# Stick-breaking attention: later key blocks summed by VectorE before the product with ones

## Chip, cores and metric

The kernel runs on one NeuronCore of a Trainium2 chip. The metric is the device time of one execution in microseconds (us); the median of three executions of the kernel before is 3760.9 us (3751.8 to 3766.9). Everything is float32 in and out.

## What is computed

The program is two blocks of a network over 512 tokens of width 1024. The second block has two layers, and each has a token mixer with 16 heads: six dilated, four differential and six stick-breaking ones. The change is in the last kind. With head width 64 and 512 queries against 512 keys it is

```
z        = q @ k.T                               # per head, q scaled by 1/8
log_fail = where(s < t, log_sigmoid(-z), 0)      # t query, s key
after    = reverse_cumsum(log_fail, keys) - log_fail
w        = where(s < t, exp(log_sigmoid(z) + after), 0)
out      = w @ v
```

So a weight is exp(z minus the sum of softplus(z) over this key and all later keys before the query).

## The kernel before

Five instruction streams (TensorE, VectorE, ScalarE, GpSimd and the DMA issuer) are written by hand as stages. An engine enters a stage only when all engines have finished the one before. Inside a stage, `l.did(...)` adds one to the engine's own semaphore, `past(...)` names a point reached by another engine, and `l.own()` is a wait for the engine's own earlier results.

The stage `mix{l}stick` (functions `st_pe`, `st_act`, `st_dve`, lines 2938 to 3049) handles six heads one after the other, in each of the two layers. Scores stand transposed: keys on the 128 partitions, queries along the free axis. Key block s (0 to 3) needs only the queries from 128·s on, so a head has 512 + 384 + 256 + 128 = 1280 columns; the table `where` packs them as block 0 in columns 0 to 511, block 1 in 512 to 895, block 3 in 896 to 1023 and block 2 in 1024 to 1279. Two heads alternate in PSUM (three banks each) and in the buffers `sp` and `wt`.

A head goes through these steps:

- TensorE `z` (L2946): four products, 1280 columns. For head 2 and later it waits until the scores of the head two before have been read (`clamped`).
- ScalarE L2994: softplus of the 1280 columns into `sp`, behind a table load.
- VectorE L3022 (`mask`): two instructions that zero the part above the diagonal in the four diagonal blocks.
- TensorE `after_sums` (L2958): on top of z in PSUM it adds, for each key block s, the product of block s with a triangular matrix of minus ones, and for every later block j its product with a full matrix of minus ones. That is ten products, with 1280 columns on the triangular matrix and 1280 on the full one.
- VectorE L3046: minimum with zero, PSUM into `wt`. ScalarE L3003: exp, behind a table load. VectorE L3022: mask again.
- TensorE `values` (L2971): four products of 1280 columns in all, and ScalarE L3015 copies the result out.

The order on TensorE is z(0), z(1), then for each head i: after_sums(i), values(i-1), z(i+2). On VectorE it is, for each i: mask of sp(i), minimum of head i-1, mask of wt(i-1). On ScalarE: softplus of i, exp of i-1, copy of i-2. At i = 4 and 5 the streams of ScalarE (L292) and VectorE (L295) also take two pieces of preparation for the next stage (rounding a part of `w_out` and of the mixer's output to a high and a low half). In VectorE's stream these two come between the mask of sp(5) and the minimum of head 4. At i = 0 VectorE also has L3038 and at i = 4 L3027, parts of the differential heads' norm. The stage that follows is the output projection (L3067 to L3069).

Of the kernel before, what the change touches and what calls it, by code (L numbers as in the profile page):

```python
# [18 lines left out]
ALU = mybir.AluOpType  # L19
# [3 lines left out]
P = 128  # L23
D = 1024
KD = D // P
T, TC = 512, 256
NT, NTC = T // P, TC // P
# [72 lines left out]
class Marks:  # L100
# [5 lines left out]
    def past(self, *key):  # L106

        lane, n = self.known.get(key, ("pe", 0))
        assert not self.final or key in self.known, key
        return self.sems[lane], n  # L110
# [25 lines left out]
def build(nc, a, out, known, final, upto, debug):  # L136
# [3 lines left out]
    with ctx:  # L140
# [21 lines left out]
        banks = ctx.enter_context(nc.psum_tensor("banks", [P, 8, 512], F32))  # L162
        used = [0]

        def shaped(ap, shape):
            if len(shape) > 1:
                names = " ".join("abcde"[:len(shape)])
                ap = ap.rearrange(f"p ({names}) -> p {names}", **{k: v for k, v in zip("abcde", shape)})
            return ap

        def region(off, *shape):

            n = int(np.prod(shape))
            if off < RING_WORDS:
                assert off + n <= RING_WORDS, (off, shape)
                return shaped(ring[:, off:off + n], shape)
            assert off + n <= ARENA, (off, shape)
            return shaped(arena[:, off - RING_WORDS:off - RING_WORDS + n], shape)
# [25 lines left out]
        past = marks.past  # L204
        V, S, TE, G = nc.vector, nc.scalar, nc.tensor, nc.gpsimd
# [4 lines left out]
        def program(l_):  # L210
# [226 lines left out]
            m = base.branch()  # L437
# [8 lines left out]
            m = base.branch()  # L446
# [149 lines left out]
            m = base.branch()  # L596
# [66 lines left out]
            for c0 in (0, 256, 512):  # L663
                u, hi, lo, n = unit(c0, 256)
# [6 lines left out]
            for j in range(NRW):  # L671
                u, hi, lo, n = unit(768 + j * P, P)
# [1715 lines left out]
            def part_five():  # L2388
# [8 lines left out]
                sbk = rest.take(3, P)  # L2397
# [424 lines left out]
                def mixer(l_, behind):  # L2822
# [7 lines left out]
                    extra = m5.at  # L2830
# [14 lines left out]
                    for u, (c0, width) in enumerate(unit_cols):  # L2845
                        n = ws[c0 // 512][0]
# [11 lines left out]
                    for c0 in sorted(list(fm) + list(tm)):  # L2858
                        n, w = ws[c0 // 512]
                        u, lo, hi = unit_of[c0]  # L2860
                        if c0 in fm:
                            i = fm[c0]
# [55 lines left out]
                    rs2 = region(y_at_ + 2 * T, 2, T)  # L2918
                    sp = region(extra, 2, 1280)
                    wt = region(hT_at + 1536, 2, 1280)  # L2920
                    nb = nm + "stick"
                    where = {0: (0, 0, 0), 1: (1, 0, 512), 3: (1, 384, 896), 2: (2, 0, 1024)}
                    flat = lambda i: banks[:, 3 * (i % 2):3 * (i % 2) + 3, :].rearrange("p a b -> p (a b)")[:, 0:1280]
# [7 lines left out]
                    for u in range(KD // 2):  # L2931
                        n = wos[u // 2][0]
# [5 lines left out]
                    def st_pe(l):  # L2938
                        def z(i):

                            if i >= 2:
                                l.wait_ge(*past(nb, "clamped", i - 2))
                            for s_ in (0, 1, 3, 2):
                                b, c, _ = where[s_]
                                n = T - s_ * P
                                ins = TE.matmul(banks[:, 3 * (i % 2) + b, c:c + n], qk[rows_of(i), 13 + i // 2, s_ * P:(s_ + 1) * P],  # L2946
                                                qk[rows_of(i), 10 + i // 2, s_ * P:T], start=(s_ != 3), stop=True, skip_group_check=(s_ == 3))
                            l.did(ins.then_inc(l.sem, 1), nb, "z", i)

                        def after_sums(i):  # L2950

                            l.wait_ge(*past(nb, "sp", i))
                            for s_ in (0, 1, 3, 2):
                                b, c, _ = where[s_]
                                n = T - s_ * P
                                for j in range(s_, NT):
                                    oj = where[j][2]
                                    ins = TE.matmul(banks[:, 3 * (i % 2) + b, c + (j - s_) * P:c + n], sbk[:, 0 if j == s_ else 1, :],  # L2958
                                                    sp[:, i % 2, oj:oj + T - j * P], start=False, stop=(j == NT - 1), skip_group_check=True)
                            l.did(ins.then_inc(l.sem, 1), nb, "zc", i)  # L2960

                        def values(h):
                            po = half(h)
                            l.wait_ge(*past(nb, "w", h))
                            if h >= 2:
                                l.wait_ge(*past(nb, "o", h - 2))
                            else:
                                l.wait_ge(*past(nb, "sub_var"))
                            for j in range(NT):
                                oj = where[j][2]  # L2970
                                ins = TE.matmul(banks[po:po + HD, 6 + h % 2, j * P:T], vt[:, j, 640 + h * HD:640 + (h + 1) * HD],  # L2971
                                                wt[:, h % 2, oj:oj + T - j * P], start=(j == 0), stop=(j == NT - 1))
                            l.did(ins.then_inc(l.sem, 1), nb, "pv", h)
                        z(0)
                        l.wait_ge(*past(nb, "squares"))
                        for k in range(2):
                            ins = TE.matmul(banks[:, 6 + k, :], ones2, sq2[:, k, :], start=True, stop=True)
                        l.did(ins.then_inc(l.sem, 1), nb, "sub_sums")
                        z(1)
                        for i in range(6):  # L2980
                            after_sums(i)
                            if i:
                                values(i - 1)
                            if i + 2 < 6:
                                z(i + 2)
                        values(5)
# [30 lines left out]
                    def st_dve(l):  # L3017
                        def mask(buf):

                            for v in (buf[:, 0:1024].rearrange("p (a n) -> p a n", a=2)[:, :, 0:P],  # L3020
                                      buf[:, 896:1152].rearrange("p (a n) -> p a n", a=2)):
                                l.did(V.tensor_tensor(v, v, sbk[:, 2, :].unsqueeze(1).to_broadcast([P, 2, P]), ALU.mult).then_inc(l.sem, 1))  # L3022
                        l.did(V.tensor_tensor(sq2, mixT[:, 3:5, :], mixT[:, 3:5, :], ALU.mult).then_inc(l.sem, 1), nb, "squares")
                        for i in range(7):
                            if i == 4:
                                l.wait_ge(*past(nb, "sub_sd"))
                                l.did(V.scalar_tensor_tensor(out=mixT[:, 3:5, :], in0=mixT[:, 3:5, :], scalar=gcols[:, 96 + l_:97 + l_],  # L3027
                                                             in1=rs2, op0=ALU.mult, op1=ALU.mult).then_inc(l.sem, 1))
                            if i < 6:
                                l.wait_ge(*past(nb, "ln", i))  # L3030
                                mask(sp[:, i % 2, :])
                                l.name_last(nb, "sp", i)
                            if i == 5:
                                split(l, on, 0, w_units[0], KD)
                                split(l, on + "m", 0, m_units[0], KD)
                            if i == 0:
                                l.wait_ge(*past(nb, "sub_sums"))
                                l.did(V.tensor_scalar(sq2, banks[:, 6:8, :], 1.0 / HD, NORM_EPS, ALU.mult, ALU.add).then_inc(l.sem, 1),  # L3038
                                      nb, "sub_var")
                            if i >= 1:  # L3040

                                h = i - 1
                                l.wait_ge(*past(nb, "zc", h))
                                if h >= 2:
                                    l.wait_ge(*past(nb, "pv", h - 2))
                                l.did(V.tensor_scalar(wt[:, h % 2, :], flat(h), 0.0, None, ALU.min).then_inc(l.sem, 1), nb, "clamped", h)  # L3046
                                l.wait_ge(*past(nb, "exp", h))
                                mask(wt[:, h % 2, :])
                                l.name_last(nb, "w", h)
                    stage(nb, pe=st_pe, act=st_act, dve=st_dve)  # L3050


# [65 lines left out]
            if me.name == "sp":  # L3118
# [8 lines left out]
                for name in debug or ():  # L3127
                    v = views[name]
# [58 lines left out]
```

## Time and profile before

| | |
|---|---|
| median of three executions | 3760.9 us |
| profiled execution | 3745.1 us |
| span of its instructions | 3743.3 us |
| mean granted TensorE clock | 0.935 |
| TensorE matmul busy | 3360.8 us, 90% |
| VectorE busy | 1483.1 us, 40% |
| ScalarE busy | 1065.6 us, 28% |
| stick stage, layer 0 / layer 1 | starts at 2113.2 / 3243.1 us, ends near 2177.4 / 3307.4 us |

Busy time is that of the hardware's own records. A float32 product is recorded as two matmul and two weight-load instructions, so ten products of a head are twenty records. PE is TensorE's matmul part, PEld its weight loads, DVE VectorE, ACT ScalarE. In the timeline a row gives start, length, engine, line and how many instructions were merged; the bracket is the idle time of the engine before it and what ended that. The length of a merged matmul row runs to the end of the last matmul in the pipeline, some 0.1 us after the next matmul may start. In this stage the two layers run alike within some 0.1 us.

### The profile page before, as it was taken

How to read it: one execution, taken by the hardware profiler on the slowest of the kernel's cores; microseconds unless marked ns; L12 is line 12 of the kernel's file. 1: busy time of each engine (PE TensorE's matmuls, PEld its weight loads, DVE VectorE, ACT ScalarE, POOL GpSimd, SP SyncE). 2: the span in 40 equal slices, each digit the busy share in tenths (PEclk: the TensorE clock that was granted, in tenths of full speed). 3: DMA queues.
4: the chain of work that ended last, by engine and by line, in shares of the span. 5: the costliest groups of instructions: out<-in, count | busy, mean ns of one | idle time of the engine just before them, and what ended most of it. 6: DMA issues, size and time to landing. Idle time of an engine off the chain costs nothing. (4 is left out here: it accounts for less than half of the span.)

```text
span 3743.3 us, 53089 instructions
## 1 busy us (share of the span) xinstructions
PE 3360.8 (90%) x23548; PEld 2516.5 (67%) x23548; DVE 1483.1 (40%) x2077; ACT 1065.6 (28%) x1663; POOL 166.7 (4%) x167
## 2 busy tenths in 40 slices
PE   6988778887988786999998889999999998789999
PEld 5856667774543333887786468877887787468877
DVE  3345655556111115333424543334333434453333
ACT  3225433321100002222323542224222323552222
POOL 0002222121000000000000000000000000000000
PEclk8989898987989997999999699999999999799999
DMA  6140000013699996222311032223232221032221
GB/s 240 46 154 1 2 3 3 13 68 147 274 373 421 421 421 221 90 90 90 106 69 57 1 101 90 90 90 108 83 102 90 75 100 57 1 101 85 95 90 40
DMA packets 173984, 441.01 MB, mean 118 GB/s; under 512 B 5954, under 2 KB 97852, under 8 KB 149180
## 3 DMA queue, kind: packets, MB, share of 16 engines
q1 hardware_dynamic: 173756, 437.61, 31.5%
q8 instruction: 187, 3.06, 0.3%
q14 instruction: 41, 0.34, 0.0%
HBM read 435.49 MB, written 2.10 MB: 117 GB/s over the span
## 5 line engine op out<-in xcount | busy, mean ns | idle before, releaser
L333 PE MATMUL banks<-mix_r,ring_r 128*128 128x512 f32 x1776 | 701.8, 395 | 0.0
L333 PE MATMUL banks<-mix_r,ffn_r 128*128 128x512 f32 x1664 | 665.8, 400 | 10.9 <-ACT mix_r L2483 4.7
L333 PE MATMUL banks<-h_r,ffn_r 128*128 128x512 f32 x1664 | 651.7, 392 | 0.0
L295 DVE TENSOR_TENSOR ring_r<-ring,ffn_r 128x2048 fp32r<-128x2048 f32 (+2 forms) x168 | 357.4, 2127 | 230.8 <-ACT ffn_r L292 230.8
L292 ACT ACTIVATE ffn_r<-ring 128x2048 fp32r<-128x2048 f32 (+2 forms) x168 | 299.7, 1784 | 479.8 <-PE banks L333 473.3
L2211 PE MATMUL banks<-ring,arena 128*64 128x512 f32 x1024 | 357.3, 623 | 51.1 <-DMA arena<-in_exp_w_up 19.1
L333 PEld LDWEIGHTS banks<-mix_r,ring_r 128*128 128x128 f32 x1776 | 335.8, 189 | 83.4
L333 PEld LDWEIGHTS banks<-mix_r,ffn_r 128*128 128x128 f32 x1664 | 315.4, 190 | 80.2 <-issue 13.1
L333 PEld LDWEIGHTS banks<-h_r,ffn_r 128*128 128x128 f32 x1664 | 315.2, 189 | 73.5
L2793 PE MATMUL banks<-ring_r,ffn_r 128*128 128x512 f32 x704 | 279.2, 397 | 0.0
L2792 PE MATMUL banks<-ffn_r 128*128 128x512 f32 x640 | 253.6, 396 | 4.7 <-DVE arena L2743 4.7
L2211 PEld LDWEIGHTS banks<-ring,arena 128*64 128x64 f32 x1024 | 113.4, 143 | 207.6 <-issue 192.7
L2794 PE MATMUL banks<-ffn_r 128*128 128x512 f32 x640 | 251.6, 393 | 0.0
L2211 PE MATMUL banks<-arena 128*64 128x512 f32 x512 | 237.5, 619 | 10.4 <-DMA ring<-in_exp_w_down 5.1
L2743 DVE TENSOR_TENSOR arena<-banks,arena 128x512 f32<-128x512 f32 x88 | 60.9, 692 | 348.6 <-PE banks L333 348.2
L2793 PEld LDWEIGHTS banks<-ring_r,ffn_r 128*128 128x128 f32 x704 | 132.1, 188 | 30.0
L2735 ACT ACTIVATE arena<-banks 128x512 f32<-128x512 f32 x88 | 52.6, 598 | 343.2 <-PE banks L333 343.2
L295 DVE TENSOR_TENSOR ffn_r<-arena,ffn_r 128x1024 fp32r<-128x1024 f32 x44 | 53.9, 1225 | 233.9 <-ACT ffn_r L292 233.9
L2792 PEld LDWEIGHTS banks<-ffn_r 128*128 128x128 f32 x640 | 120.3, 188 | 35.6 <-issue 6.3
L2794 PEld LDWEIGHTS banks<-ffn_r 128*128 128x128 f32 x640 | 120.2, 188 | 29.1
L2739 DVE TENSOR_TENSOR arena<-banks,arena 128x512 f32<-128x512 f32 x88 | 60.9, 692 | 194.6 <-ACT arena L2735 194.6
L292 ACT ACTIVATE ffn_r<-arena 128x1024 fp32r<-128x1024 f32 x44 | 46.6, 1059 | 280.0 <-PE banks L2794 266.8
(431 smaller groups left out, 4996.1 us busy)
## 6 DMA issues: line engine op xcount, KB each, us to landing
ring<-in_exp_w_up SPq DMA_DIRECT2D x24, 2048.0 KB, 16.3
ring<-in_exp_w_down SPq DMA_DIRECT2D x23, 2048.0 KB, 21.3
ring<-in_w_ffn_gate SPq DMA_DIRECT2D x44, 1024.0 KB, 5.4
ring<-in_w_ffn_up SPq DMA_DIRECT2D x44, 1024.0 KB, 8.0
ring<-in_w_ffn_down SPq DMA_DIRECT2D x20, 2048.0 KB, 7.7
ring<-in_w_in SPq DMA_DIRECT2D x17, 2048.0 KB, 8.3
ring<-in_exp_w_gate SPq DMA_DIRECT2D x17, 2048.0 KB, 17.6
arena<-in_exp_w_gate SPq DMA_DIRECT2D x15, 2048.0 KB, 18.6
```

Source lines behind the costliest of these rows:

```text
L292: l.did(S.activation(hi, x_, ACT.Copy).then_inc(l.sem, 1), name, "hi", v)
L295: l.did(V.tensor_tensor(lo, x_, hi, ALU.subtract).then_inc(l.sem, 1), name, "lo", v)
L333: ins = TE.matmul(m[1](bank), m[2], m[3], start=m[4], stop=m[5])
L2211: ins = TE.matmul(banks[64 * e:64 * e + 64, b0 + hf, :], lhs(kk, e), w[:, k, hf * 512:(hf + 1) * 512], start=(kk == 0), stop=(kk == KD - 1))
L2735: l.did(S.activation(hid[:, f, :], bank, ACT.Sigmoid).then_inc(l.sem, 1), nm, "sig", f)
L2739: l.did(V.tensor_tensor(hid[:, f, :], bank, hid[:, f, :], ALU.mult).then_inc(l.sem, 1))
L2743: l.did(V.tensor_tensor(hid[:, f, :], bank, hid[:, f, :], ALU.mult).then_inc(l.sem, 1))
L2792: TE.matmul(bank, h_hi, w_hi[:, c, ns], start=(f == 0), stop=False)
L2793: TE.matmul(bank, h_hi, w_lo[:, c, ns], start=False, stop=False)
L2794: ins = TE.matmul(bank, h_lo, w_hi[:, c, ns], start=False, stop=(f == NF - 1))
```

## The change

For three groups of later key blocks VectorE now adds the blocks first (they all meet the same matrix), and TensorE multiplies the sum once. Written as (queries of block q): for key block 1 the blocks 2 and 3 are summed at q3 (`after3`); for key block 0 the blocks 1 and 2 are summed at q2, and 1, 2 and 3 at q3 (`after2`). Products with the full matrix fall from 1280 to 768 columns per head and from six to five in number; the ones with the triangular matrix stay.

```diff
+ after3, after2 = region(extra + 2560, 2, P), region(extra + 2560 + 2 * P, 2, 2 * P)
 def after_sums(i):
     l.wait_ge(*past(nb, "sp", i))
+    from_ = lambda j, m: sp[:, i % 2, where[j][2]:where[j][2] + m * P]
+    later = {3: [], 2: [(1, from_(3, 1))], 1: [(1, from_(2, 1)), (2, after3[:, i % 2, :])],
+             0: [(1, from_(1, 1)), (2, after2[:, i % 2, :])]}
     for s_ in (0, 1, 3, 2):
         b, c, _ = where[s_]
         n = T - s_ * P
-        for j in range(s_, NT):
-            oj = where[j][2]
-            ins = TE.matmul(banks[:, 3 * (i % 2) + b, c + (j - s_) * P:c + n], sbk[:, 0 if j == s_ else 1, :],
-                            sp[:, i % 2, oj:oj + T - j * P], start=False, stop=(j == NT - 1), skip_group_check=True)
+        ins = TE.matmul(banks[:, 3 * (i % 2) + b, c:c + n], sbk[:, 0, :], from_(s_, NT - s_),
+                        start=False, stop=(s_ == 3), skip_group_check=True)
+        if s_ == 0:
+            l.wait_ge(*past(nb, "sums", i))
+        for m, rest_ in later[s_]:
+            ins = TE.matmul(banks[:, 3 * (i % 2) + b, c + m * P:c + m * P + rest_.shape[1]], sbk[:, 1, :], rest_,
+                            start=False, stop=(m == later[s_][-1][0]), skip_group_check=True)
     l.did(ins.then_inc(l.sem, 1), nb, "zc", i)
 # st_dve, after mask(sp[:, i % 2, :]) and its name:
+ if i >= 2:
+     l.wait_ge(*past(nb, "zc", i - 2))
+ l.wait_ge(*l.own())
+ two, v = after2[:, i % 2, :], sp[:, i % 2, :]
+ l.did(V.tensor_tensor(after3[:, i % 2, :], v[:, 1152:1280], v[:, 896:1024], ALU.add).then_inc(l.sem, 1))
+ l.did(V.tensor_tensor(two[:, 0:P], v[:, 640:768], v[:, 1024:1152], ALU.add).then_inc(l.sem, 1))
+ l.wait_ge(*l.own())
+ l.did(V.tensor_tensor(two[:, P:2 * P], v[:, 768:896], after3[:, i % 2, :], ALU.add).then_inc(l.sem, 1), nb, "sums", i)
```

## Rows read from the trace of the kernel before

**Rows 1.** The page: span, and busy time, share of span and instructions.

```profile
span 3743.3 us, 53089 instructions
PE 3360.8 (90%) x23548; PEld 2516.5 (67%) x23548; DVE 1483.1 (40%) x2077; ACT 1065.6 (28%) x1663; POOL 166.7 (4%) x167
```

**Rows 2.** Groups by line, whole trace: busy us, mean ns | idle before.

```profile
L2958 PE MATMUL banks<-arena 128*128 128x256 f32 (+3 forms) x240 | 60.3, 410 | 0.0
```

**Rows 3.** Timeline, layer 0, one steady head: start us, us, engine, line.

```profile
2145.37 2.37 PE L2971 MATMUL banks<-arena 128*64 128x512 f32 x8
2145.48 1.49 DVE L3046 TENSOR_SCALAR arena<-banks 128x1280 f32<-128x1280 f32 x1 [2.50 <-PE banks L2958]
2147.01 1.27 ACT L3003 ACTIVATE arena<-arena 128x1280 f32<-128x1280 f32 x1 [3.52 <-DVE arena L3046]
2147.67 2.42 PE L2946 MATMUL banks<-arena 64*128 64x512 f32 x8
2148.91 1.28 ACT L2994 ACT_TABLE_LOAD   x1
2150.02 4.60 PE L2958 MATMUL banks<-arena 128*128 128x512 f32 x20
2150.20 1.24 ACT L2994 ACTIVATE arena<-banks 128x1280 f32<-128x1280 f32 x1
2151.47 0.76 DVE L3022 TENSOR_TENSOR arena<-arena 128x256 f32<-128x256 f32 x2 [1.21 <-ACT arena L2994]
2154.66 1.49 DVE L3046 TENSOR_SCALAR arena<-banks 128x1280 f32<-128x1280 f32 x1 [2.42 <-PE banks L2958]
```

**Rows 4.** Timeline, layer 0, from the fifth head's sums to the last values.

```profile
2159.20 4.60 PE L2958 MATMUL banks<-arena 128*128 128x512 f32 x20
2163.27 0.76 DVE L3022 TENSOR_TENSOR arena<-arena 128x256 f32<-128x256 f32 x2 [5.02 <-ACT arena L2994]
2163.95 2.28 DVE L295 TENSOR_TENSOR ring_r<-ring,ffn_r 128x2048 fp32r<-128x2048 f32 x1
2166.03 4.60 PE L2958 MATMUL banks<-arena 128*128 128x512 f32 x20
2166.15 1.22 DVE L295 TENSOR_TENSOR mix_r<-arena,h_r 128x1024 fp32r<-128x1024 f32 x1
2167.28 1.48 DVE L3046 TENSOR_SCALAR arena<-banks 128x1280 f32<-128x1280 f32 x1
2168.80 1.27 ACT L3003 ACTIVATE arena<-arena 128x1280 f32<-128x1280 f32 x1 [4.27 <-DVE arena L3046]
2170.11 0.76 DVE L3022 TENSOR_TENSOR arena<-arena 128x256 f32<-128x256 f32 x2 [1.34 <-ACT arena L3003]
2170.92 2.37 PE L2971 MATMUL banks<-arena 128*64 128x512 f32 x8 [0.28 <-DVE arena L3022]
2174.42 2.37 PE L2971 MATMUL banks<-arena 128*64 128x512 f32 x8 [1.13 <-DVE arena L3022]
```

**Rows 5.** Timeline of VectorE elsewhere: pairs of 128x128, and a dependent instruction.

```profile
235.50 0.48 DVE L944 TENSOR_TENSOR arena<-arena 128x128 f32<-128x128 f32 x2
236.01 0.69 DVE L948 TENSOR_TENSOR arena<-arena 128x512 f32<-128x512 f32 x1
239.24 0.48 DVE L953 TENSOR_TENSOR arena<-arena 128x128 f32<-128x128 f32 x2
```

**Rows 6.** Timeline of PE in both layers where the clock is low.

```profile
2125.99 3.17 PE L2946 MATMUL banks<-arena 64*128 64x512 f32 x8 [1.58 <-DVE arena L3046]
2129.09 7.17 PE L2958 MATMUL banks<-arena 128*128 128x512 f32 x20
...
3259.06 7.10 PE L2958 MATMUL banks<-arena 128*128 128x512 f32 x20
```

**Rows 7.** Stretches, layer 0: length; busy PE, PEld, DVE, ACT, POOL; granted clock; DMA.

```profile
2127.60:2134.20 6.60, 6.60 (x15) 3.75 (x14) 1.19 (x4) 5.88 (x6) 0.00 (x0) 0.50 0.00 0
2173.20:2174.40 1.20, 0.09 (x1) 0.00 (x0) 0.76 (x2) 0.96 (x2) 0.00 (x0) 1.00 0.00 0
```

## Prediction

> **What bounds the kernel now.** I read the page first: TensorE is busy 90% of the 3743.3 us span [rows 1], so work taken off TensorE can show. How much of it this change can reach is read from the groups by line: the products it touches (L2958) are busy 60.3 us in both layers together [rows 2], 1.6% of the span. Cutting them by a fifth (2560 to 2048 columns a head) can give at most about 12 us. That ceiling is below what a measurement of this kernel can tell from no change (0.5%, 18.8 us); the rest of the work is to say how much of the 12 us survives.
>
> For that the timeline of the stage is read, first in a steady head [rows 3]. TensorE starts values at 2145.37, z at 2147.67, the sums at 2150.02, and the next head's sums at 2159.20 [rows 4]. So values take 2.30 us, z 2.35, and the sums 9.18 - 4.65 = 4.53 us; TensorE has no gap, it is the bound here. The other loop runs through VectorE and ScalarE: minimum (starts 2145.48), exp, copy, table load, softplus, mask (2151.47 + 0.76 = 2152.23). That is 6.75 us, and the next minimum waits another 2.42 us, for TensorE's sums. 2.42 us is the cover that the added VectorE work has in a steady head.
>
> At the end of the stage the roles change [rows 4]. The mask of sp(5) is at 2163.27, then VectorE has the two pieces for the next stage (2.28 and 1.22 us), and only then the minimum of head 4, at 2167.28. The sums of head 4 had ended at about 2159.20 + 4.53 = 2163.73. From the mask of sp(5) on, VectorE's order decides: minimum, exp 2168.80, mask 2170.11, values 2170.92 after 0.28 us of idle TensorE, and the last values at 2174.42 after 1.13 us idle. TensorE is not the bound there.
>
> **The change part by part.**
>
> *Fewer columns.* Per head 512 of 2560 columns go and one of ten products. By columns the sums lose 4.53 × 512/2560 = 0.91 us; by instructions alone (18 records for 20) 0.45 us. The 512, 384, 256 and 128 wide products are 1, 2, 3 and 4 before and 1, 1, 2 and 5 after, so the short ones grow by one. z does 1280 columns in 2.35 us and the sums do 2560 in 4.53, so a column costs about the same in both mixtures: I take 0.90.
>
> *Where this counts.* The sums of heads 0 to 3 lie on the bounding path: head 0's end releases the minimum of head 0 and z(2), those of 1 to 3 are in TensorE's gapless run. That is 4 × 0.90 = 3.6 us a layer. In head 1 the clock is at half [rows 6], where a fifth of 7.17 us is 1.4; but the half-clock stretch has its own length (the granted clock is 0.50 from 2127.6 to 2134.2 [rows 7]), and work taken from it is replaced by other work at half clock, so I count 0.90 there too. The sums of head 4 end 3.55 us before VectorE comes to them, and those of head 5 end at 2166.03 + 4.53 = 2170.56 while VectorE is on the mask of wt(4) until 2170.87: both gains are worth nothing.
>
> *Three additions per head.* They are 128×128 float32. Two back to back take 0.48 us, and an instruction that depends on them starts 0.03 us after (235.50 + 0.48 to 236.01) [rows 5]. Wait 0.03 + pair 0.48 + wait 0.03 + one 0.28 (0.48 less the 0.20 by which the second follows the first) = 0.82 us. The bounds are 0.6 (three at a spacing of 0.20, waits free) and 1.3 us (three like the 0.42 us of a masked 128×256: the two masks take 0.76 of it, spaced by 0.34).
>
> The Trainium skill (VectorE: DVE Perf Modes, Terms) says a pipeline flush follows every op and the next can't issue before it is through. By that the three would not overlap and cost about 0.1 us more; the trace shows 0.48 for a pair, so there is some overlap, and I use the trace.
>
> *Their place in steady heads.* VectorE's slack of 2.42 falls to 2.42 - 0.90 - 0.82 = 0.70 us: still TensorE-bound, nothing lost. Queued behind the additions are the minimum of the head before, and behind that ScalarE's exp. The wait for zc(i-2) costs nothing: VectorE passed the same point before the minimum of head i-2. For head 0 the additions push L3038 by 0.82 us, covered by the wait for the second softplus.
>
> *TensorE's new wait.* It stands behind the first triangular product (512 columns, 4.53 × 512/2560 = 0.9 us). The additions end 0.82 us after the mask, so even head 0, whose mask is done only as the sums begin, isn't held. In head 5 the mask ends at 2164.03, the additions at 2164.85, and the sums come over a microsecond later. No cost.
>
> *Their place at the end.* Here there is no cover: the additions of head 5 stand before the two pieces and the minimum of head 4. That chain moves 0.82 us later, once a layer.
>
> Sum per layer: -3.6 + 0.82 = -2.8 us; for two layers -5.6 us.
>
> *The clock.* The gap of 1.58 us ahead of z(2) is followed in both layers by a fall: the sums take 7.17 and 7.10 us where others take 4.60 [rows 6], and the clock stands at 0.50 (1.2 GHz) [rows 7]. The extra is 0.75 us in z and 2.57 in the sums, 3.3 us. The gap of 1.13 us near the end is not followed by one [rows 7]. The change makes a new gap: the sums of head 5 now end 0.90 earlier relative to the start and the values of head 4 come 0.82 later, and the sums start earlier by what head 4 saves. So 0.28 becomes 0.28 + 0.90 + 0.90 + 0.82 = 2.9 us, longer than the one that was followed by a fall. I expect a fall there. It can cost from nothing to 3.4 us (half of a 6.8 us stretch), and about 1 us hides in the gap before the last values; I take 1.5 us a layer, 3.0 in all. The Trainium skill (TensorE: Matmul & The Clock Gate, Why this matters for your kernels) warns only of gaps well above the 1.58 us seen here; by that neither gap should be followed by a fall, the trace disagrees for the first, and the new one would be free.
>
> Result: -5.6 + 3.0 = -2.6 us. Against the profiled execution's own 3745.1 us that is 3742.5. The median of the three shown is 3760.9, 15.8 us above it, so single executions of one program differ by more than the effect; on the median, 3760.9 - 2.6 = 3758.3.
>
> **Rivals.**
>
> 1. *The early fall goes.* The gap ahead of z(2) keeps its 1.58 us but comes 0.9 us earlier relative to the work before it, and a gap of 1.13 us was followed by no fall. For it: these two gaps are near each other in size. Against: both layers had the fall. Gain 2 × 3.3 more: -2.6 - 6.6 = -9.2, 3752 on the median.
> 2. *The new gap is free of a fall.* -5.6 us, 3755.
> 3. *Slower: the gap near the end is followed by a full half-clock stretch.* Place: values of heads 4 and 5 and the first products of the next stage, all of which TensorE then bounds. Price 3.4 us a layer, nothing hidden. It decides from 2.8 us a layer on. -5.6 + 6.8 = +1.2 us, 3762.
> 4. *VectorE becomes the bound in every head.* It needs additions above 2.42 - 0.90 = 1.5 us. At the upper bound of 1.3 it doesn't, unless ScalarE's table load slips too. If the additions took 2 us: 0.5 us in about four heads a layer, and 2 us at the end: -3.6 + 2.0 + 2.0 = +0.4 a layer, +0.8 in all, 3762.
> 5. *The change doesn't cut TensorE's time by columns* (0.45 a head): -1.8 + 0.8 + 1.5 = +0.5 a layer, +1, 3762.
>
> **Chances.** Forecast 0.45, rival 1 0.2, rival 2 0.12, rival 3 0.13, rivals 4 and 5 0.05 each. All of them lie within 10 us of the old median; the three executions before spread over 15 us, and this spread, not the mechanism, sets most of the range: 3745 to 3768. More than 18.8 us either way would need a cause that no row shows or unlike executions: 0.04 faster, 0.03 slower, 0.93 within.
>
> **What would show it.** The sums should show 18 records and about 3.7 us a head instead of 4.60, and steady heads a period of about 8.3 us for 9.18. VectorE should show two 128×128 additions, then one, within 0.8 us of the mask, and a minimum in the steady head that still waits for TensorE, about 0.7 us. No wait of TensorE on the additions. At the end the gap before the values of head 4 should be near 2.9 us, with the clock low after it. If the stage (64.2 us from the first z to the end) shortens by more than 4 us in a layer, the early fall has gone; if it isn't shorter, the clock at the end took the gain. Wrong would be: a period that stays above 9 us, or a time outside the range with the stage's length as forecast.

## The result, and the profile after

The changed kernel takes 3736.3 us (median of 12 executions, 3729.0 to 3746.1) and the kernel before, measured beside it, 3752.9 us (12 executions, 3745.4 to 3766.9): a ratio of 0.9949, interval 0.9934 to 0.9964. That is 0.5% faster, about what was called the least that a measurement can tell, where 0.07% was forecast, and the time is below the stated range. Later comparisons, each beside the kernel before on one chip, gave 0.9976 (0.9959 to 0.9993) and 0.9973 (0.9954 to 0.9993). The first difference is the largest of the three.

The page of the changed kernel begins:

```profile
span 3738.6 us, 53085 instructions
PE 3350.3 (90%) x23524; PEld 2509.2 (67%) x23524; DVE 1492.9 (40%) x2113; ACT 1065.3 (28%) x1663; POOL 167.5 (4%) x167
```

Against [rows 1] TensorE has 24 records less (two for each of twelve heads) and VectorE 36 instructions more (three for each). The groups by line show the sums as two lines now, triangular and full matrix; they answer to [rows 2]:

```profile
L2960 PE MATMUL banks<-arena 128*128 128x512 f32 (+3 forms) x96 | 35.1, 469 | 0.0
L2965 PE MATMUL banks<-arena 128*128 128x128 f32 (+1 forms) x120 | 23.1, 309 | 0.0
```

Their sum, 58.2 us, is hardly below the 60.3 of before. Busy time misleads here, because the records overlap: in the rows below the first sums end at 2158.36 + 1.13 = 2159.49 and the next start at 2159.32. With many short records more of the time is counted twice. The starts tell the cost. This is a steady head of the changed kernel in layer 0, the answer to [rows 3]:

```profile
2156.00 2.42 PE L2947 MATMUL banks<-arena 64*128 64x512 f32 x8
2158.36 1.13 PE L2960 MATMUL banks<-arena 128*128 128x512 f32 x2
2159.32 0.82 PE L2965 MATMUL banks<-arena 128*128 128x128 f32 x4
2159.97 0.81 PE L2960 MATMUL banks<-arena 128*128 128x384 f32 x2
2160.62 0.61 PE L2965 MATMUL banks<-arena 128*128 128x128 f32 x4
2161.06 0.82 PE L2960 MATMUL banks<-arena 128*128 128x128 f32 x4
2161.72 0.38 PE L2965 MATMUL banks<-arena 128*128 128x128 f32 x2
2162.03 2.37 PE L2978 MATMUL banks<-arena 128*64 128x512 f32 x8
```

The sums run from 2158.36 to 2162.03: 3.67 us for 4.53. No idle time stands before L2965, so TensorE doesn't wait for the additions. VectorE's minimum in the steady head before this one still waits for TensorE, 0.65 us where about 0.7 was forecast:

```profile
2153.81 1.49 DVE L3061 TENSOR_SCALAR arena<-banks 128x1280 f32<-128x1280 f32 x1 [0.65 <-PE banks L2965]
```

The end of the same stage, the answer to [rows 4]:

```profile
2162.42 0.76 DVE L3029 TENSOR_TENSOR arena<-arena 128x256 f32<-128x256 f32 x2 [5.01 <-ACT arena L3001]
2163.28 0.29 DVE L3044 TENSOR_TENSOR arena<-arena 128x128 f32<-128x128 f32 x1
2163.49 0.28 DVE L3045 TENSOR_TENSOR arena<-arena 128x128 f32<-128x128 f32 x1
2163.81 0.29 DVE L3047 TENSOR_TENSOR arena<-arena 128x128 f32<-128x128 f32 x1
2164.02 2.28 DVE L295 TENSOR_TENSOR ring_r<-ring,ffn_r 128x2048 fp32r<-128x2048 f32 x1
...
2170.99 2.37 PE L2978 MATMUL banks<-arena 128*64 128x512 f32 x8 [2.91 <-DVE arena L3029]
...
2174.49 2.37 PE L2978 MATMUL banks<-arena 128*64 128x512 f32 x8 [1.13 <-DVE arena L3029]
```

From the mask to the first piece is 1.60 us where it was 0.68: the three additions cost 0.92 us. The gap before the values of head 4 is 2.91 us, 0.28 before. The products behind it take 2.37 us as ever: no fall of the clock follows. The answer to [rows 6 and 7] is where the forecast failed. The timeline of TensorE around the early gap, and then three stretches (length; busy PE, PEld, DVE, ACT, POOL; granted clock; DMA):

```profile
2129.38 2.46 PE L2947 MATMUL banks<-arena 64*128 64x512 f32 x8 [1.58 <-DVE arena L3061]
2131.77 2.07 PE L2960 MATMUL banks<-arena 128*128 128x512 f32 x2
2133.64 1.49 PE L2965 MATMUL banks<-arena 128*128 128x128 f32 x4
```

```profile
2129.38:2131.60 2.22, 2.22 (x8) 1.26 (x8) 0.76 (x2) 2.20 (x2) 0.00 (x0) 1.00 0.00 0
2131.80:2135.00 3.20, 3.20 (x8) 1.99 (x8) 1.55 (x5) 3.16 (x4) 0.00 (x0) 0.50 0.02 5
2135.20:2177.50 42.30, 37.62 (x156) 22.15 (x154) 20.25 (x33) 26.52 (x25) 0.00 (x0) 1.00 0.00 0
```

The gap is still 1.58 us and the clock still falls to 0.50, but it is back after 3.4 us where it took 6.8.

Measured from the first z of the stage, layer 0, in us:

| | before | changed | moved in this part |
|---|---|---|---|
| z(2) starts (head 0's sums) | 12.78 | 11.92 | -0.86 |
| z(3) starts (head 1's sums, clock at half) | 25.28 | 21.89 | -2.53 |
| z(5) starts (heads 2 and 3) | 43.64 | 38.54 | -1.71 |
| values of head 4 start | 57.71 | 53.53 | +0.92 |
| output projection starts | 64.30 | 60.13 | +0.01 |

The stage is 4.17 us shorter, and 4.18 in layer 1 (64.31 to 60.13): 8.4 us. Outside, the profiled pair differs the other way: the first z of layer 0 starts at 2113.21 before and at 2117.46 after, in code that is the same. From one stage to the next (1065.6 and 1066.2 us) and from the second to the end (435.9 and 434.7) this pair agrees within about 1 us; another trace of the changed kernel has 1062.6 us from one stage to the next, so these stretches scatter too.

### The profile page after: what moved, and what is told of

It reads as the page before. It is cut to its first block and busy times, and to the rows that moved or that the text cites. A ratio compares the mean times of both kernels' runs of the same rounds, so it can differ in the third digit from the quotient of the medians.

```text
span 3738.6 us, 53085 instructions
## 1 busy us (share of the span) xinstructions
PE 3350.3 (90%) x23524; PEld 2509.2 (67%) x23524; DVE 1492.9 (40%) x2113; ACT 1065.3 (28%) x1663; POOL 167.5 (4%) x167
## 5 line engine op out<-in xcount | busy, mean ns | idle before, releaser
L333 PEld LDWEIGHTS banks<-mix_r,ffn_r 128*128 128x128 f32 x1664 | 315.7, 190 | 80.0 <-issue 12.8
```

What stands on the lines that cost most here:

```text
L333: ins = TE.matmul(m[1](bank), m[2], m[3], start=m[4], stop=m[5])
```

## Experiments

In all of them "the stage" is the time from the first z to the first product of the output projection, read from the timeline of TensorE, in both layers.

**Is it the stage alone? (copies of both kernels)** No edit.

> The kernel before, unchanged, as a second copy. Measured so far: 12 executions of it with a median of 3752.9 us and 12 of the changed kernel with 3736.3, 16.6 us apart, while the stick-breaking stage in the two traces is shorter by 4.2 us in each layer, 8.4 in all. Theory A (only the stage, the rest is scatter between executions): this copy agrees with the kernel before within 5 us, and its stage takes 64.3 us in each layer again. Rival B (one kernel differs elsewhere): the copy has the time of the kernel before, but stretches outside the stage are longer than in the changed kernel in every trace.

> The changed kernel, unchanged. Theory A (only the stage): on the same chip it is 8 to 9 us faster than the kernel before. Rival B (something outside the stage too): 15 to 18 us faster again, and its trace has stretches outside the stage shorter than those of the copy of the kernel before by 8 us. For the stage itself: 60.1 us a layer, half-clock stretch 3.4 us where it was 6.8, no fall after the 2.9 us gap near the end.

> The changed kernel once more, beside the others on the same chip. If the first comparison's 16.6 us was scatter, it is 8 to 9 us faster than the kernel before here, with a stage of 60.1 us; rival: 16 us again.

Measured: the copy of the kernel before 3749.5 us beside 3746.9 for the original, ratio 1.0011 (0.9997 to 1.0024), stages 64.29 and 64.30 us. The copy of the changed kernel 0.9976, stages 60.12 and 60.17; once more 0.9973, stages 60.13 and 60.18. The kernel before ran 113 times in all, with a median of 3748.0 us and a spread from 3732.7 to 3766.9; the changed one 34 times, median 3736.9. The difference of the means is 11.0 us (ratio 0.9971, interval 0.9964 to 0.9978 by resampling; these were not all on one chip).

What follows: 8.4 us is what the traces show, and the two later comparisons agree with it. The interval of the first one (0.9934 to 0.9964, some 14 to 25 us) leaves it out. About half of its 16.6 us has no place in the traces and did not come again, so it is taken for scatter; that is argued, not shown. The 3760.9 us on which the forecast stood was 12.9 us above the median of all 113. The traces say where most of the scatter is made: the first z of layer 0 starts anywhere from 2103.3 to 2129.1 us in the fourteen traces of this study, all of it in code that no kernel changes, while the stage of one kernel repeats to 0.1 us (in one kernel below it doesn't, and the text says why). Of the 2.6 us between 8.4 and 11.0 no trace shows a place; the interval just reaches 8.4. Without the first comparison the means of the other executions (101 and 22) are 9.7 us apart, interval 6.0 to 13.2.

**The two halves of the change, alone.** In one the additions are left out, the buffers filled once:

```diff
+                        l.did(V.memset(region(extra + 2560, 768), 0.0).then_inc(l.sem, 1))
                         for i in range(7):
...
                                 l.name_last(nb, "sp", i)
-                                if i >= 2:
-                                    l.wait_ge(*past(nb, "zc", i - 2))
-                                l.wait_ge(*l.own())
-                                two, v = after2[:, i % 2, :], sp[:, i % 2, :]
-                                l.did(V.tensor_tensor(after3[:, i % 2, :], v[:, 1152:1280], v[:, 896:1024], ALU.add).then_inc(l.sem, 1))
...
-                                if s_ == 0:
-                                    l.wait_ge(*past(nb, "sums", i))
```

> The changed kernel without VectorE's additions: the two summed buffers are filled once with zeros before the loop and TensorE multiplies those, so the sums over later blocks are left out; TensorE's products have the same shapes. My theory: the additions cost 0.82 us once a layer, at the end, where VectorE's order decides, and nothing in the steady heads: 1.6 us less than the changed kernel, stage 59.3 us. Rival: the additions are hidden nowhere or everywhere: 0.8 us in each of five heads, 8 us less in all, or no difference.

Measured: stage 59.20 us in both layers, 0.93 less than the changed kernel; the gap before the values of head 4 is 1.99 us for 2.91. The time, 0.9973 of before, can't tell it from the changed kernel; the stage can.

In the other the three additions and their waits are put into the kernel before, unused:

> The kernel before with the three additions per head made on VectorE and not used; TensorE keeps its ten products. My theory: +0.8 us a layer at the end, stage 65.1 us, 1.6 us slower than the kernel before. If something outside the stage (rival B: what is in VectorE's stream or the additional instructions) makes the changed kernel faster, this one is faster too, by some 8 us less 1.6.

Measured: stage 65.23 and 65.21 us, 0.92 more than before; ratio 1.0007 (0.9992 to 1.0022). The two sides give the same price, once a layer, at the end. In the steady heads the additions cost nothing, with either TensorE program. Nothing in them makes the kernel faster elsewhere.

**What decides the end of the stage.** VectorE's two pieces move ahead of the last mask, first in the changed kernel and then in the kernel before:

```diff
+                            if i == 5:
+                                split(l, on, 0, w_units[0], KD)
+                                split(l, on + "m", 0, m_units[0], KD)
                             if i < 6:
                                 l.wait_ge(*past(nb, "ln", i))
                                 mask(sp[:, i % 2, :])
...
-                            if i == 5:
-                                split(l, on, 0, w_units[0], KD)
-                                split(l, on + "m", 0, m_units[0], KD)
```

> The changed kernel with VectorE's two pieces for the next stage moved ahead of the mask of sp(5), into the 5 us in which VectorE waits for the last softplus. My theory: at the end of the stage VectorE's order (mask, additions, two pieces, minimum) decides; without the pieces in it the minimum of head 4 starts 3.4 us earlier, TensorE becomes the bound again, the last values start at about 2.8 us earlier and the stage takes 57.3 us a layer for 60.13: 5.6 us less in all. Rival: ScalarE or the last softplus decides and the stage stays at 60 us.

> The same move in the kernel before. My theory: there the last sums end at the same time as VectorE comes free, so only 0.1 us a layer is won (stage 64.2 us for 64.30); the savings of the change in heads 4 and 5 and the price of the additions are what the move brings back only in the changed kernel. Rival: the move is worth the same 2.8 us in both kernels (stage 61.5).

Measured: the changed kernel's stage falls to 57.45 and 57.42 us, 2.7 less, 3733.7 us, ratio 0.9968 (0.9952 to 0.9985) to the kernel before; the kernel before's to 64.20 and 64.21, 0.1 less, ratio 0.9989 (0.9974 to 1.0004). The end of the changed kernel's stage, layer 0, with the pieces moved:

```profile
2175.40 2.37 PE L2978 MATMUL banks<-arena 128*64 128x512 f32 x8
2179.15 2.37 PE L2978 MATMUL banks<-arena 128*64 128x512 f32 x8 [1.38 <-DVE arena L3029]
```

The 2.91 us gap before the values of head 4 is gone. So VectorE's order hid the savings of heads 4 and 5 and charged for the additions; ahead of the move the two kernels differ by 4.2 us a layer, after it by 6.8.

**The clock: is it the gap?** Three unused products go into TensorE's gap ahead of z(2), in both kernels, and leave 0.29 us of it:

```diff
                             if i:
                                 values(i - 1)
+                            if i == 0:
+                                l.wait_ge(*past(nb, "sub_var"))
+                                for _ in range(3):
+                                    TE.matmul(banks[:, 7, 0:256], sbk[:, 1, :], sp[:, 0, 0:256], start=True, stop=True, skip_group_check=True)
```

> The same three products in the kernel before. If the gap is the cause, the 6.8 us stretch is gone and the stage takes 60.9 us a layer for 64.30. Rival: 64.3 us as before.

> The changed kernel with three further products (128x256 each, into a bank not in use, never read) in TensorE's 1.58 us gap ahead of z(2). If that gap is what the fall of the clock follows, the half-clock stretch of 3.4 us in head 1's sums is gone and the stage takes 58.4 us a layer for 60.13. Rival (the fall comes from the z products or from something periodic): the stretch stays, 60.1 us.

Measured in the kernel before: stage 60.98 and 60.99 us, as expected, 3735.2 us, ratio 0.9975 (0.9958 to 0.9991). Its stretch over the whole stage shows the clock never down:

```profile
2103.30:2164.20 60.90, 58.55 (x226) 34.78 (x226) 24.78 (x35) 37.33 (x33) 0.00 (x0) 1.00 0.00 1
```

In the changed kernel the early fall goes too, but the stage only falls to 59.70 and 58.49 us (58.4 expected), and its ratio to the kernel before stays at 0.9974 (0.9953 to 0.9995). The fall has moved to the end, with 6.8 us in layer 0 and 3.4 in layer 1, where less of it lies under the values. The stretches of layer 1 (one ahead of the gap, one behind it):

```profile
3254.80:3305.60 50.80, 48.68 (x198) 29.52 (x198) 26.55 (x48) 33.96 (x29) 0.00 (x0) 1.00 0.00 1
3306.60:3309.60 3.00, 2.93 (x4) 0.97 (x5) 1.66 (x3) 1.27 (x1) 0.00 (x0) 0.50 0.00 0
```

The 2.91 us gap near the end, which no fall followed in the changed kernel, has one here. "Follows" is not quite the word: the clock is already down before TensorE starts again, 0.1 us before the gap's end in layer 1 and 0.9 us before it in layer 0. In layer 0 the gap ends at 2180.99:

```profile
2178.10:2180.00 1.90, 0.00 (x0) 0.00 (x0) 0.74 (x1) 1.12 (x1) 0.00 (x0) 1.00 0.00 0
2180.20:2181.00 0.80, 0.01 (x1) 0.01 (x1) 0.80 (x3) 0.56 (x1) 0.00 (x0) 0.50 0.00 0
```

The early fall came 1.4 us (before) and 2.3 us (changed) after TensorE had started again. With the gap filled there is no early fall, so the gap is its cause; but whether a gap has one, and for how long, isn't set by its length alone: behind the 1.99 us gap of the kernel without additions there is none, behind every one of 1.58 us there is.

**The clock: why 3.4 us where it was 6.8?** Two kernels keep the gap at 1.58 us and shift only its time. In the changed kernel two unused products lengthen head 0's sums; in the kernel before two products of head 0 are left out:

```diff
+                            if i == 0:
+                                l.wait_ge(*past(nb, "sub_var"))
+                                for _ in range(2):
+                                    ins = TE.matmul(banks[:, 7, 0:256], sbk[:, 1, :], sp[:, 0, 0:256], start=True, stop=True, skip_group_check=True)
                             l.did(ins.then_inc(l.sem, 1), nb, "zc", i)
```

```diff
                                 for j in range(s_, NT):
+                                    if i == 0 and s_ == 0 and j in (1, 3):
+                                        continue
```

> The changed kernel with two unused 128x256 products (0.85 us) at the end of head 0's sums, so that the gap ahead of z(2) keeps its 1.58 us and comes as late after the first z as in the kernel before; the sums of head 1 are the changed ones. Theory P (when the gap comes decides how long the clock stays down): the half-clock stretch is 6.8 us again and the stage 60.1 + 0.9 + 1.7 = 62.7 us. Theory Q (what TensorE does after the gap, the shorter sums of head 1, decides): the stretch stays 3.4 us and the stage is 61.0 us.

> The kernel before without two of head 0's products (key block 0 with later blocks 1 and 3, 512 columns), so these two parts of the sums are left out; all else is the kernel before. The 1.58 us gap comes 0.9 us earlier, as in the changed kernel. Theory P: the half-clock stretch is 3.4 us and the stage 64.3 - 0.9 - 1.7 = 61.7 us. Theory Q: it stays 6.8 us and the stage is 63.4 us.

Each of the two ran once, so only the stages are compared. Measured: the shortened kernel before has stages of 61.76 and 61.81 us. Its timeline, and its stretches around the fall:

```profile
2127.87 3.73 PE L2960 MATMUL banks<-arena 128*128 128x512 f32 x16
2133.19 2.79 PE L2946 MATMUL banks<-arena 64*128 64x512 f32 x8 [1.58 <-DVE arena L3048]
2135.91 5.88 PE L2960 MATMUL banks<-arena 128*128 128x512 f32 x20
```

```profile
2135.60:2138.40 2.80, 2.80 (x4) 1.18 (x4) 0.76 (x2) 2.50 (x3) 0.00 (x0) 0.50 0.00 0
2139.00:2183.00 44.00, 41.90 (x168) 25.05 (x166) 17.89 (x24) 26.80 (x25) 0.00 (x0) 1.00 0.00 0
```

The half-clock stretch is 3.4 us with all ten products in head 1, so theory Q falls and P stands. In both kernels the gap's shift and the length of head 0's sums ahead of it change together; which of the two decides was not separated. The padded changed kernel has its 6.8 us stretch back, and at the end something that P had not announced:

```profile
2126.47 3.28 PE L2947 MATMUL banks<-arena 64*128 64x512 f32 x8 [1.58 <-DVE arena L3065]
...
2169.75 7.05 PE L2982 MATMUL banks<-arena 128*64 128x512 f32 x16 [2.91 <-DVE arena L3033]
```

```profile
2128.20:2134.60 6.40, 6.40 (x16) 3.87 (x15) 1.85 (x6) 5.59 (x5) 0.00 (x0) 0.50 0.01 3
2168.90:2175.30 6.40, 5.55 (x11) 2.21 (x12) 2.92 (x5) 2.45 (x3) 0.00 (x0) 0.50 0.00 0
```

Its stage is 63.84 and 63.85 us where 62.7 was expected. The rest is the second fall: from the first of the last two heads' values to the end of the second it takes 7.05 us, where the changed kernel has 3.50 + 2.37 = 5.87. The same 2.91 us gap stands in three kernels of this study: no fall follows it in the changed kernel (three traces, six layers), and one does where the early stretch was taken away (the three products) or made longer (the two).

**A version meant to beat both.** The two edits together, the pieces ahead of the last mask and the three products in the early gap:

> The changed kernel with both edits of the runs before: VectorE's two pieces ahead of the mask of sp(5), and three unused products in the gap ahead of z(2). My theory: the gap at the end is 1.4 us instead of 2.9, so no fall follows it as it did with the products alone, and both gains add: stage 57.4 - 1.65 = 55.8 us a layer, 8.5 us a layer and 17 us in all less than the kernel before (ratio 0.9955). Rival: the fall that the products avoid comes back at the end, as in the run before: stage 57 to 58 us.

Measured: 3732.8 us, ratio 0.9959 (0.9944 to 0.9973), against 0.9973 for the changed kernel on the same chip; these two intervals overlap, and the medians are 4.3 us apart, so that it beats the changed kernel is read from the stage, not from the time. The stage takes 55.76 us in both layers, as expected (55.8), and the clock is at 1.00 throughout:

```profile
2121.80:2177.40 55.60, 53.29 (x214) 31.49 (x214) 29.61 (x53) 37.24 (x33) 0.00 (x0) 1.00 0.00 1
```

The end of its stage in the timeline:

```profile
2170.64 2.37 PE L2978 MATMUL banks<-arena 128*64 128x512 f32 x8
2174.39 2.37 PE L2978 MATMUL banks<-arena 128*64 128x512 f32 x8 [1.38 <-DVE arena L3033]
```

The 2.91 us gap is gone, and 1.38 us before the last values is left.

## Why the prediction was wrong, step by step

- *Fewer columns*: 0.90 us a head was forecast, 0.86 measured (4.53 to 3.67). Right.
- *Where it counts*: heads 0 to 3 only, 3.6 us a layer forecast, 3.4 measured without the clock. Right; moving the two pieces showed the hidden rest directly.
- *Three additions*: 0.82 us forecast, 0.92 measured, from both sides. The waits are 0.10 us before the first and 0.04 before the last where 0.03 was taken for each. The sentence that named the Trainium skill (VectorE: DVE Perf Modes, Terms: the next operation can't issue before the pipeline is empty) gave some 0.1 us more, and so the better sum, but not for its reason: the additions start 0.21 us apart and last 0.29, so they do overlap.
- *Their place*: hidden in steady heads, on the path once a layer. Right. VectorE still waits 0.65 us for TensorE in a steady head.
- *TensorE's new wait*: no cost. Right.
- *The clock*: this step failed. It said that the early fall stays as it was and that the new gap would be followed by a fall costing 1.5 us a layer. The gap came as forecast (2.91 us for 2.9), but no fall followed, and the early stretch halved to 3.4 us, which saved 1.7 us a layer. The term was put at +3.0 us in all and measured -3.3. Rival 1 had the early saving at twice its size: not the whole stretch went, but half. Rival 2 had the new gap right. That rival 1's sum of -9.2 us is near the 8.4 measured is luck: it took 3.3 us too much for the early fall and charged 3.0 for one at the end that did not come. The sign given for rival 1, a stage shorter by more than 4 us, misled too: the stage is 4.17 us shorter and the early fall is still there. The Trainium skill (TensorE: Matmul & The Clock Gate, Why this matters for your kernels) warns only of idle gaps of TensorE that are longer than any in this stage. That rule would have given the right answer for the new gap in the changed kernel, and the wrong one for the same gap in the padded kernel and for the 1.58 us gap everywhere.
- *From the sum to the median*: the second failure, and the one that put the time outside the range: even the -8.4 of the traces, laid on 3760.9, gives 3752.5. The sum was made against the profiled execution (3745.1 us) and then laid on the median of three executions (3760.9). The median of 113 is 3748.0. With the forecast's -2.6 that gives 3745.4, with the -8.4 of the traces 3739.6; the changed kernel's median over 34 is 3736.9. The text had noted the 15.8 us between the two and should have put the centre between them and the lower end near 3735.

What stays open: the rule by which the shift of a gap by under 1 us changes the length of the half-clock stretch and what comes of a gap some 40 us later (the shifts were tried, the rule was not found); and the 2.6 us between traces and pooled times.

## What to carry to other kernels

Before pricing a cut on the busiest engine, walk the stage head by head and mark where another engine's order decides: there the cut is worth nothing until that order is changed, as the two pieces moved ahead of the mask showed (2.7 us a layer in the changed kernel, 0.1 in the one before). A small change of TensorE's schedule can carry a clock term about as large as itself, as it did here (-3.3 us beside -5.0), and the padded kernel shows that it can have the other sign; taking one fall away can bring another back later: look at the granted clock over the whole stage. And when executions of one program spread over 30 us, judge a change of 8 by the length of its stage in the traces, and never centre a forecast on a median of three.

## What the runs showed of the hardware

In the stick-breaking stage every half-clock stretch had one of two lengths, 3.4 or 6.8 us, each with the clock at 0.50 (1.2 GHz). Shifting the same 1.58 us gap by 0.86 us earlier or later changed one into the other, in both directions. A 2.91 us gap had no fall in three traces of the changed kernel, and one in two kernels that differed from it only some 40 us earlier; there the clock fell 0.1 to 0.9 us before the gap's end. Wherever there was an early fall it came 13.8 to 14.5 us after the first z, whether the gap had ended 12.8 or 11.9 us after it.
